# Hybrid decoder block on eight cores: squares summed as rows by four products, the tokens' factors made from sums that come back from memory, and a key's split moved behind the score

### Which function is being tuned?

```python
y = xf * lax.rsqrt(jnp.mean(xf * xf, axis=-1, keepdims=True) + EPS)   # rms_norm, then times g
...
dots = jnp.einsum('bqhd,bsd->bqhs', iqb.astype(jnp.float32), ikf)
score = jnp.einsum('bqhs,bqh->bqs', jax.nn.relu(dots), iwb)
score = jnp.where(causal[None], score, -jnp.inf)
top_val, top_idx = lax.top_k(score, topk)          # topk = 256, over 1,024 keys
```

### What does the change do?

The sum of squares over a token's 1,024 channels was finished by eight fp32 products with a column of ones, which give the tokens' sums on partitions (128 by 8), in the middle of the index queries. It now splits the partial squares into high and low parts (a copy on ScalarE, a subtraction on VectorE) and sums each by two fp32r products of 512 columns against `pick`, which puts each half of the tokens on one of two rows. They run at the end of the index queries. ScalarE copies the rows out; they are stored to memory and loaded back as 8 by 128. The factors are then made from that tile by small steps between the score steps of heads 0, 1 and 2, stored, and read back twice: along a row for all partitions (as before) and as 128 by 8 (`rr8`), for the values. The factors' transpose on TensorE goes. The last value head is scaled later, on GpSimd. On ScalarE the high part of key pair 3's weights and the low halo blocks move from before the Relus in among them, and on VectorE the low part of key pair 3's weights moves from behind head 1's score step to behind the last one.

```diff
-    o = ["ik", ("k", 0), ("w", C_IQ), ("w", C_IQ + 1), "iw", "ssq", ("w", C_IQ + 2), "iwt", "v7", "rrt", "iq"]
+    o = ["ik", ("k", 0), ("w", C_IQ), ("w", C_IQ + 1), "iw", ("w", C_IQ + 2), "iq", "iwt", "v7", "ssq"]
...
-            wait_evacuated(sp, "rrt")
+
+            wait_evacuated(sp, "ssq")
+            sp.dma_start(ssq_dram.rearrange("(n t) p -> n (t p)", n=2), ssq_row[0:2]).then_inc(ssq_stored, 16)
+            sp.wait_ge(ssq_stored, 16)
+            sp.dma_start(ssq_t[0:ST], ssq_dram).then_inc(ssq_in, 16)
+            sp.wait_ge(rr_done, 1)
             sp.dma_start(rr_dram, rr_row[0:ST]).then_inc(rr_stored, 16)
             sp.wait_ge(rr_stored, 16)
             sp.dma_start(rrms_bc[:], rr_dram.rearrange("t p -> (t p)").partition_broadcast(P)).then_inc(rrms_in, 16)
+            sp.dma_start(rr8[:], rr_dram.rearrange("t p -> p t"), allow_slow_non_contiguous=True).then_inc(rr8_in, 16)
...
-                take("ssq")
-                pe.wait_ge(square_sum, SUMS)
-                for t in range(ST):
-                    last = T.matmul(psum("ssq")[:, t:t + 1], sq[:, 0, t * P:(t + 1) * P], ones[:, 0:1], start=True,
-                                    stop=True)
+                pe.wait_ge(pick_set, 2)
+                for n, (x, done) in enumerate(((sq_hi, sq_hi_done), (sq_lo, sq_lo_done))):
+                    pe.wait_ge(done, 1)
+                    for a, cols in enumerate(HALVES):
+                        last = T.matmul(psum("ssq")[0:2, HALF:S], pick[:, 1 - a:3 - a], x[:, cols], start=n + a == 0,
+                                        stop=n + a == 2)
                 ends(last, "ssq")
...
-                pe.wait_ge(rr_done, 1)
-                ends(T.transpose(psum("rrt")[0:ST, 0:P], rr8[:], ident), "rrt")
...
-            four_pairs("iq", C_IQ, [(), (index_weights, token_squares), (small_transposes,), ()])
+            four_pairs("iq", C_IQ, [(), (index_weights,), (), (small_transposes, token_squares)])
...
+            act.wait_ge(square_sum, SUMS)
+            A.copy(sq_hi[:], sq[:, 0]).then_inc(sq_hi_done, 1)
             hi_upto(C_KEY[1])
...
                 A.activation(rel[:, hh % 2], psum(("dots", hh))[:], ACT.Relu).then_inc(freed(("dots", hh)), 1)
+                if hh == 1:
+                    act.wait_ge(var_done, 1)
+                    sqrt(root_t[0:ST], var_t[0:ST])
+                if hh == 3:
+                    low_halo_blocks()
+                if hh == 5:
+                    hi_upto(C_KEY[3])
...
+                if hh == 0:
+                    dve.wait_ge(ssq_in, 16)
+                    V.tensor_scalar(var_t[0:ST], ssq_t[0:ST], 1.0 / D, EPS, ALU.mult, ALU.add).then_inc(var_done, 1)
                 if hh == 1:
-                    lo_upto(C_KEY[3])
+                    dve.wait_ge(var_done, 1)
+                    v, root, inv, t = (x[0:ST] for x in (var_t, root_t, rr_row, step_t))
+                    inverse_sqrt(0, v, root, inv, t)
+                    V.tensor_tensor(inv, inv, t, ALU.mult).then_inc(rr_done, 1)
                 if hh == 3:
                     halo_weights()
+            lo_upto(C_KEY[3])
             dve.wait_ge(rrms_in, 16)
             step(score_step, V.tensor_tensor(score[:], score[:], rrms_bc[:], ALU.mult))
```

More of the change, by code:

```diff
@@ L194, in slots, with build @@
     return place, before, lap
-def build(nc, xT, gain_dram, iw_dram, wts, consts, cbias_dram, hbias_dram, gfin_dram, out_dram, hs_dram, rr_dram):
+def build(nc, xT, gain_dram, iw_dram, wts, consts, cbias_dram, hbias_dram, gfin_dram, out_dram, hs_dram, rr_dram, ssq_dram):
     f32, f32r, bf16 = mybir.dt.float32, mybir.dt.float32r, mybir.dt.bfloat16
@@ L208, in build @@
     PLACE, held = {}, [0] * 4
-    fixed = {"ik": 0, ("k", 0): 1, "iq": 2, "ssq": 3, "v7": 1, "rrt": 0, "iw": 1, "iwt": 0, "hdots": 2, ("k", 1): 1,
+    fixed = {"ik": 0, ("k", 0): 1, "iq": 2, "ssq": 1, "v7": 1, "iw": 1, "iwt": 0, "hdots": 2, ("k", 1): 1,
              "hscore": 3, ("k", 2): 0, ("k", 3): 1, "hcol": 2}
@@ L242, in build @@
     rr_row = at("rr_row", [P], f32, CV + 20 * KB)
+    ssq_row = at("ssq_row", [HALF], f32, CV + 12 * KB)
+    ssq_t, var_t, root_t, step_t = (at(f"tokens{i}", [P], f32, CV + 14 * KB + 4 * P * i) for i in range(4))
+    sq_hi, sq_lo = (at(f"sq_{x}", [S], f32r, CV + (16 + 4 * i) * KB) for i, x in enumerate(("hi", "lo")))
     compared = [at(f"compared{q}", [S + P], bf16, CV + 2 * q * (S + P)) for q in range(2)]
@@ L303, in build @@
     rr8 = own("rr8", [ST])
+    pick = own("pick", [4], f32r)
     iw_T, iw_tok, wsel, wsel_st = own("iw_T", [NQ]), own("iw_tok", [NH]), own("wsel", [2]), own("wsel_st", [2], f32r)
@@ L353, in build @@
         rr_stored, rrms_in = sem("rr_stored"), sem("rrms_in")
+        ssq_stored, ssq_in, rr8_in, pick_set = sem("ssq_stored"), sem("ssq_in"), sem("rr8_in"), sem("pick_set")
+        sq_hi_done, sq_lo_done, v7_scaled = sem("sq_hi_done"), sem("sq_lo_done"), sem("v7_scaled")
         xo_done, xo_scaled = sem("xo_done"), sem("xo_scaled")
@@ L612, in _ @@
             for n in range(WARM_UP):
-                T.matmul(psum("ssq")[:, 0:P], ones[:], ones[:], start=True, stop=True)
+                T.matmul(psum("hscore")[:, 0:P], ones[:], ones[:], start=True, stop=True)
             for n in range(4):
-                T.matmul(psum("ssq")[:, 0:P], warm[:, 0:P], warm[:, 0:P], start=True, stop=True)
+                T.matmul(psum("hscore")[:, 0:P], warm[:, 0:P], warm[:, 0:P], start=True, stop=True)
             wait_x(pe, 0, HALVES[0])
             for n in range(4):
-                T.matmul(psum("ssq")[:, 0:2 * NQ], warm[:, 0:P], warm[:], start=True, stop=True)
+                T.matmul(psum("hscore")[:, 0:2 * NQ], warm[:, 0:P], warm[:], start=True, stop=True)
             first_blocks = [b.start for b in PIECE_BLOCKS]
@@ L1021, in _, with low_halo_blocks @@
             A.copy(iq_hi[:, 0:2], by_pair("iq")[:, 0:2]).then_inc(iq_hi_done, 1)
+            act.wait_ge(square_sum, SUMS)
+            A.copy(sq_hi[:], sq[:, 0]).then_inc(sq_hi_done, 1)
             hi_upto(C_KEY[1])
-            act.wait_ge(square_sum, SUMS)
             act.wait_ge(ik_lo_done, 2)
             A.copy(v7_T[HD:P], psum("ik")[HD:P]).then_inc(freed("ik"), 1)
-            wait_evacuated(act, "ssq")
-            sqrt(small[:, 8:16], small[:, 0:8])
             hi_upto(C_KEY[2])
-            wait_output(act, "rrt")
-            A.copy(rr_row[0:ST], psum("rrt")[0:ST, 0:P]).then_inc(freed("rrt"), 1)
             wait_output(act, "iq")
             A.copy(iq_hi[:, 2:HT], by_pair("iq")[:, 2:HT]).then_inc(iq_hi_done, 1)
[L1033 to L1040, removed]
+            wait_output(act, "ssq")
+            A.copy(ssq_row[0:2], psum("ssq")[0:2, HALF:S]).then_inc(freed("ssq"), 1)
+            def low_halo_blocks():
+                wait_evacuated(act, "iq")
+                act.wait_ge(blocks_zero, 1)
+                for a in range(2):
+                    A.copy(halo_blocks(HEAD_ROWS[1 - a], a),
+                           halo_queries(iq_lo, HEAD_ROWS[a])).then_inc(iq_blocks_done, 1)
             def raw_keys(p):
@@ L1167, in _ @@
             act.wait_ge(mcol_done, 1)
-            wait_evacuated(act, "v7")
+            act.wait_ge(v7_scaled, 1)
             A.copy(v_st[:, :, NH - 1, 0], v7_f[:]).then_inc(v7_hi_done, 1)
             act.wait_ge(gc_applied, DT // 2)
+            act.wait_ge(rr8_in, 16)
             for t in range(ST):
@@ L1295, in _ @@
             G.memset(ones[:], 1.0).then_inc(ones_set, 1)
+            G.memset(pick[:].bitcast(f32), 0.0).then_inc(pick_set, 1)
+            pool.wait_ge(pick_set, 1)
+            G.memset(pick[:, 1:2].bitcast(f32), 1.0).then_inc(pick_set, 1)
             pool.wait_ge(iw_hi_done, 1)
@@ L1365, in _ @@
             keys_lo(3)
+            pool.wait_ge(rr8_in, 16)
+            wait_evacuated(pool, "ssq")
+            G.tensor_tensor(v7_f[:], v7_f[:], rr8[:].unsqueeze(2).to_broadcast([P, ST, HD]),
+                            ALU.mult).then_inc(v7_scaled, 1)
             pool.wait_ge(rank_step, 1 + 2 * (ST - POOL_RANKS))
@@ L1526, in _ @@
                                    ALU.add).then_inc(freed("iw"), 1)
[L1528 to L1534, removed]
+            dve.wait_ge(sq_hi_done, 1)
+            V.tensor_tensor(sq_lo[:], sq[:, 0], sq_hi[:].bitcast(f32), ALU.subtract).then_inc(sq_lo_done, 1)
             dve.wait_ge(iq_hi_done, 1)
@@ L1542, in _ @@
             wait_output(dve, "v7")
-            V.tensor_tensor(v7_f[:], by_head(psum("v7")[:, 0:HALF]), rr8[:].unsqueeze(2).to_broadcast([P, ST, HD]),
-                            ALU.mult).then_inc(freed("v7"), 1)
+            V.tensor_copy(v7_f[:], by_head(psum("v7")[:, 0:HALF])).then_inc(freed("v7"), 1)
             lo_upto(C_KEY[1])
@@ L1563, in _ @@
             dve.wait_ge(cbias_in, 16)
-            wait_evacuated(dve, "rrt")
+            wait_evacuated(dve, "iwt")
             for hh in range(NH):
@@ L1646, in _ @@
             V.tensor_tensor(score[:], score[:], cbias[:], ALU.add).then_inc(mask_done, 1)
```

(6 more changed lines are left out.)

### Where does the old version spend its time?

One profiled execution on the slowest core, in us unless ns is written; L12 is line 12 of the kernel. 1 busy time (PEld: TensorE's weight loads), 2 busy tenths in 40 slices (PEclk: granted clock), 3 DMA queues, 4 the chain that ended last, 5 costly groups with the idle time before them and its releaser, 6 DMA issues.

```text
span 355.4 us, 6300 instructions; the slowest of 8 cores (354.0 to 355.4 us)
## 1 busy us (share of the span) xinstructions
PE 345.8 (97%) x2497; PEld 322.4 (91%) x2497; DVE 282.2 (79%) x524; ACT 155.5 (44%) x239; POOL 101.9 (29%) x85
## 2 busy tenths in 40 slices
PE   8699999999999999999999999999999999999993
PEld 8588967888999999999998999999999999999983
DVE  2679789999999968999978884216777888886964
ACT  4697565532582227300469871233101122216932
POOL 0001012699799916900430000023002222220000
PEclk9999999999999999999999999999999999999998
DMA  7996430356999964133349524899999999549921
GB/s 154 332 322 210 147 119 3 118 178 194 265 305 361 300 267 136 43 118 118 120 145 297 200 73 159 240 320 341 346 329 330 323 344 336 192 178 314 313 85 60
DMA packets 23989, 77.61 MB, mean 218 GB/s; under 512 B 2828, under 2 KB 4628, under 8 KB 23832
## 3 DMA queue, kind: packets, MB, share of 16 engines
q1 hardware_dynamic: 22484, 73.78, 64.0%
q10 hardware_dynamic: 1476, 3.43, 3.4%
HBM read 74.29 MB, written 0.54 MB: 211 GB/s over the span
## 4 chain that ended last, share of the span: by engine, by line
PE 92%; DMA 2%; DVE 2%; issue 1%; ACT 1%; SPq 0%; DVEq 0%; ACTq 0%
PE pair L572 47%; PE pair L562 10%; PE pair L563 10%; PE pair L564 10%; DMA w_raw<-wts_dram 2%; PE pair L596 2%; PE pair L598 2%; PE pair L605 2%; PE pair L706 2%; PE pair L857 2%; PE pair L803 1%; PE pair L843 1%; PE pair L834 1%; PE pair L832 1%; DVE probs L1626 1%
## 5 line engine op out<-in xcount | busy, mean ns | idle before, releaser
L572 PE MATMUL pair<-hg,w_raw 128*128 128x130 f32 x704 | 79.1, 274 | 0.0
L572 PEld LDWEIGHTS pair<-hg,w_raw 128*128 128x128 f32 x704 | 78.9, 190 | 0.0
L572 PE MATMUL pair<-xo,w_raw 128*128 128x130 f32 (+1 forms) x576 | 66.5, 275 | 0.0
L572 PEld LDWEIGHTS pair<-xo,w_raw 128*128 128x128 f32 x576 | 65.7, 191 | 0.3
L434 POOL TENSOR_TENSOR w_lo<-w_raw,w_hi 128x1024 fp32r<-128x1024 f32 x10 | 23.6, 2369 | 65.0 <-ACT w_hi L972 65.0
L1581 DVE MAX8 top<-score 128x8 f32<-128x1024 f32 x32 | 39.3, 1227 | 1.0
L1582 DVE MATCH_REPLACE8 score<-top,score 128x1024 f32<-128x1024 f32 x32 | 38.7, 1209 | 0.0
L972 ACT CAST w_hi<-w_raw 128x1024 fp32r<-128x1024 f32 x29 | 29.4, 1047 | 1.3 <-DMA w_raw<-wts_dram 1.3
L1255 ACT ACTIVATE sg<-y 128x256 f32<-128x256 f32 x11 | 4.6, 417 | 57.6 <-DVE y L1757 57.6
L1750 DVE TENSOR_SCALAR y<-upm,const 128x128 f32<-128x128 f32 x44 | 23.5, 577 | 0.8
L434 DVE TENSOR_TENSOR w_lo<-w_raw,w_hi 128x1024 fp32r<-128x1024 f32 x19 | 22.1, 1219 | 2.5 <-ACT w_hi L972 2.4
(11 more groups left out here) (259 smaller groups left out, 678.9 us busy)
## 6 DMA issues: line engine op xcount, KB each, us to landing
w_raw<-wts_dram SPq DMA_DIRECT2D x125, 512.0 KB, 8.0
x_in<-xT_dram SPq DMA_DIRECT2D x8, 256.0 KB, 8.5
x_in<-xT_dram SPq DMA_DIRECT2D x4, 512.0 KB, 11.9
k_st<-k_lo ACTq DMA_DIRECT2D x8, 256.0 KB, 6.1
w_raw<-wts_dram SPq DMA_DIRECT2D x4, 256.0 KB, 8.7
s_bc<-hs_dram ACTq DMA_DIRECT2D x1, 1024.0 KB, 4.5
x_res<-xT_dram SPq DMA_DIRECT2D x8, 65.0 KB, 3.3
cbias<-cbias_dram SPq DMA_DIRECT2D x1, 512.0 KB, 18.4
```

What stands on the lines that cost most here:

```text
L572: last = T.matmul(out, w_raw[s][:, first_block + k], x[:, k, cols], start=k == 0, stop=k == blocks - 1)
```

### How long did it take before?

| what | us |
|---|---|
| median of 3 runs (lowest to highest) | 359.58 (356.61 to 360.1) |
| the profiled execution's own time | 357.34 |
| its span on the slowest core | 355.4 |
| TensorE busy (share of the span) | 345.8 (97%) |
| VectorE / ScalarE / GpSimd busy | 282.2 / 155.5 / 101.9 |
| TensorE's share of the chain that ended last | 92% |
| the factors' transpose on TensorE (L664) | 0.27 |
| the factors' five steps on VectorE, 8 columns each (L1481 to L1533) | 39.18 to 40.20 |
| factors' store issued (L518), next issue behind its arrival (L520) | 41.85, 43.96 |
| bias added to the halo's score on GpSimd (L1332), and its reader on TensorE (L753) | 73.13 to 75.52, 77.74 |

### What was predicted before the run?

TensorE was taken to bound the kernel from index queries through key pairs. Of 1.0 us saved, most would be stopped at the dots of heads 6 and 7, leaving 0.2 to 0.5 us: 359.0 us expected, range 356.0 to 361.2.

### Did it help?

The kernel now needs 1.3% more time.

The changed kernel is slower. It took 1.0129 times the kernel before, with a 95% interval of 1.009 to 1.0169, that is 4.6 us of some 358; on the changed kernel's side this rests on two times only, 362.86 and 362.91 us. The plain medians of 8 runs each are 381.52 us (362.86 to 383.15) and 358.65 us (356.61 to 360.1), but in six of the eight runs of the changed kernel some cores had a mean granted clock near 0.92, and such runs are left out of this ratio and of those further down.

A forecast was written before the change was run, and what follows sets the result against it.

The forecast's parts named there:

- TensorE's saving: Squares' products on TensorE: eight fp32 at 1.68 us become four fp32r at 0.92; factors' transpose, 0.27, goes; 1.0 us in all.
- the dots of heads 6 and 7: TensorE, a microsecond early, stands for the PSUM pair that Relu 4 frees when it did before; 0.2 to 0.5 us left over.
- The road to it: VectorE's path to Relu 4: sums back at 47.5 us, then scores of heads 1 and 2 and small steps end near 51.4.
- A trip to memory: Sums copied out near 43.2 us; a store and a load at about 2.1 us each bring them back at 47.5.
- The five small steps: On VectorE between the scores of heads 1 and 2 (1.3 us each): 1.0 us together.
- this is absorbed: VectorE's rounds start some 1.4 us later, from split subtraction (1.2 us) and small steps; its 2.96 us idle at 129 us absorbs it.
- GpSimd's work on the halo's score: The halo's score on GpSimd comes 1.4 us later and uses most of its 2.2 us of slack, no more.
- the weight queue: Delayed issue of weight chunks hits a stretch with empty queues.
- A slow road back for the sums: Sums return 3 us later, VectorE holds score 1 and Relu 4, TensorE stands 2.5 us: 362; slower by over 1% given 0.07.

### Why was the prediction wrong?

The prediction forecast no change worth measuring (359.0 us, 356.0 to 361.2); the kernel became 1.3% slower.

The main cause: the copy of a key pair's low parts into `k_st` came 1.3 us closer to a burst of weight loads, and by sharing the DMA engines with it took 7.5 us to land instead of 4.3. The work behind it on ScalarE and GpSimd came some 4 us later (3.95 us for GpSimd's last low key part on one core), the last such copy was issued 3.6 us later in the mean, and on seven of eight cores TensorE stood 1.5 to 2.7 us for that one at the halo's attention logits. With the weight loads held back until that copy had landed, and nothing else altered, it landed in 4.27 us, the wait was gone on all cores, and the kernel took 1.0031 instead of 1.0129 times the time before; what was left went with waits for the weights, 1.0 us in the mean. With only a 2.5 us delay put into the kernel before, ahead of VectorE's scaling of the score by the tokens' factors, behind which GpSimd starts its work on the keys, the copy took 10.9 us and TensorE waited 3.1 to 5.3 us, on the four cores with a mean clock of 0.984 or more.

Two parts of the change made the copy late, each by half. In the kernel before, it was issued 1.64 us ahead of the end of key pair 3 (its lead), behind which the weight loads start. With only key pair 3's weight split moved behind the last score step the lead was 1.00 us, since in its old place the split had taken time in which VectorE else waits for ScalarE; the copy still landed in 4.58 us. With the whole change it was 0.32 us, and 0.99 us when only the small steps for the tokens' factors were taken out of the score loop; the copy then landed in 4.48 us, and the mean span was 354.3 us against 354.5 before. So the moved split cost next to nothing alone. The small steps alone were not tried: their 0.67 us would leave a lead of 0.97 us, an estimate, at which a copy landed in time in both variants.

Point by point:

- TensorE's saving was right. The prediction counted 1.0 us for the squares' products and the dropped transpose; from the first index query to the first dots it went from 11.0 to 10.0 us.
- That TensorE would give most of it back at the dots of heads 6 and 7, since a Relu would empty their PSUM pair no earlier than before, was right: it stood for 0.6 us there.
- The road to it was mis-sized twice, with errors that nearly cancelled. A trip to memory was taken as 2.1 us each way, and VectorE was to wait for the sums until 47.5 us; the queue waited 1.0 us for the store of the sums, and VectorE did not wait at all. (The three terms it added for VectorE, 47.5 and 2.6 and 1.0, make 51.1, where it wrote near 51.4.) The five small steps were taken as 1.0 us, their time before on 8 columns; on 128 columns they took 2.1, the reciprocal alone 0.94 instead of 0.20.
- The step that failed is "this is absorbed". The lateness itself was near the forecast: it said that VectorE's rounds would start some 1.4 us later, and counted from the first index query they came 1.1 us later on core 3 (0.8 us on the clock of the trace). But the prediction let it end in VectorE's own 2.96 us of idle time at 129 us, which is still there (2.71 us on that core). It followed only one other reader of the scaled score's timing, GpSimd's work on the halo's score, and did find slack there: TensorE did not wait for that. It left out the key copies that GpSimd's same chain feeds, and so put at nothing what they cost: 3.2 us more from issue to landing and 1.85 us of TensorE's time in the mean. It even named the weight queue, and looked only for a delay of that queue's issues, not for what else was on the DMA engines when they come.
- A slow road back for the sums was named as the strongest way to a slower kernel, at 362 us. The time is close to what was measured, the mechanism is not the one that acted.

The sum that the traces give, as a mean over the cores: TensorE reaches the first dots 0.3 us earlier (1.1 us saved, 0.8 lost since the index queries began later in this execution), loses 0.7 us up to the queries, 1.85 us at the halo's logits, and on two of the eight cores, where its clock fell after that wait, 1.5 us more, 0.4 in the mean. -0.3 + 0.7 + 1.85 + 0.4 = 2.65 us, against 357.1 - 354.5 = 2.6 us. The 0.8 us is not of the change's making: in the changed kernel with the weight loads held back the index queries began at 31.0 us in the mean, before at 30.9, in this execution at 31.7. The metric takes the slowest core, which had the late input, a 2.5 us wait and the lower clock together.

The Trainium skill (DMA: Bandwidth & Descriptors, section "Issuing engines are not separate DMA queues") says that transfers started from different engines run on the same 16 DMA engines and interleave there. The traces agree: ScalarE's queue issued the key copies and SyncE's the weights, and the copies' landing time went from 4.3 to 7.5 us with the weights beside them.

### What carries over to other kernels?

When an engine off the critical path comes later, follow every chain that it feeds down to its transfers, and lay these beside the bursts that other queues issue then: a margin of a microsecond between a short copy and a burst can be worth three. Count small steps at their new shape, not by their number. And the number to watch here is neither the wait nor the copy alone but the lead: at 1.0 us or more the copy landed in 4.3 to 4.6 us, at 0.5 in 6.5, at 0.3 in 7.5, and 0.6 us behind the burst in 10.9.

### What did the runs show of the hardware that was not expected?

**How steep the collision is.** Two copies of 256 KB each, of which the first is issued ahead of the burst by 1 us or more, land in 4.3 to 4.6 us in the mean over the cores; at a lead of 0.5 us in 6.5, at 0.3 us in 7.5, and issued 0.6 us behind it in 10.9 us. With a lead of 0.3 us and the burst held back it was 4.27 us.

**A reciprocal of 128 columns is dear.** It took 0.94 us on 8 partitions, where a multiply of the same shape took 0.28; for 8 columns, on 128 partitions, they were 0.20 and 0.17. Per column that is (0.94 - 0.20) / 120 = 6.2 ns against (0.28 - 0.17) / 120 = 0.9 ns.

**Two engines side by side.** GpSimd's subtraction `relh` took 3.37 us with a VectorE subtraction of 128 by 1,024 beside it (3.36 to 3.38 on all eight cores) and 2.39 us without. The Trainium skill (SBUF — State Buffer, section "Who interferes with whom") says that a VectorE instruction with two SBUF inputs contends with a GpSimd instruction that reads SBUF; the 0.98 us more is near the 1.22 us that VectorE's instruction took.

**The clock after a short wait.** After its 2.5 us wait core 1 was granted a lower clock. Windows of core 1 of the changed kernel (length of the window, busy time of PE, PEld, DVE, ACT and POOL, then clock, DMA share, GB/s):

```profile
126.00:130.00 4.00, 1.48 (x12) 1.04 (x12) 3.90 (x6) 0.63 (x2) 3.76 (x4) 1.00 1.02 304
130.00:134.00 4.00, 4.00 (x12) 3.10 (x11) 0.75 (x1) 1.00 (x1) 1.86 (x4) 0.57 0.31 122
134.00:138.00 4.00, 4.00 (x33) 3.81 (x32) 2.72 (x4) 0.00 (x0) 0.00 (x0) 1.00 0.00 0
```

```profile
129.59 5.51 PE L815 MATMUL pair<-k_st,qb 128*128 128x512 f32 x16 [2.52 <-DMA k_st<-k_lo]
```

TensorE was busy for 1.48 of the 4 us ahead of the fall. A grant of 0.57 is nearly the lower of the two levels (1.2 of 2.4 GHz) for the next 4 us. The 16 products of the halo's logits took 5.51 us instead of 3.96, so a wait of 2.5 us cost 4. Core 2, with a wait of 2.73 us, fell too; core 7, with 2.36, did not, and in a variant with key pair 3's low weight part made behind VectorE's scaling of the score one core fell after 1.94 us and another did not after 2.13, so the length of the wait alone does not tell.
